# Opening of a hybrid SSD and attention block: x loads, tile scaling, order of first convolution products and last z units

## What was changed

The load of x tile 2 no longer waits for the first half of the z weights. Odd tiles are scaled on VectorE, even ones on ScalarE as before; the scaling of a tile is listed ahead of the next tile's statistics. The nine first products are taken block by block, no longer quarter by quarter. After the first block's fourth product, `ident(0)` and the last z unit of the first half are listed, then the rest of the first three blocks. In iterations 10 and 11 the z units are listed ahead of the transposes.

```diff
         h_, bh = hb[t % 2], B_hb[t % 2]
-        K.op("act", lambda e: e.activation(out=h_[:], in_=xt, func=AF.Copy, scale=rstd), r=[bx, B_stat[t]], w=[bh])
+        if t % 2:
+            K.op("dve", lambda e: e.tensor_scalar(out=h_[:], in0=xt, scalar1=rstd, scalar2=None, op0=ALU.mult),
+                 r=[bx, B_stat[t]], w=[bh])
+        else:
+            K.op("act", lambda e: e.activation(out=h_[:], in_=xt, func=AF.Copy, scale=rstd), r=[bx, B_stat[t]], w=[bh])
...
     a_load(1)
-    a_load(2, [B_wz0a])
+    a_load(2)
     a_load(3)
...
-    first9 = [(b, g) for g in range(3) for b in range(3)]
+    first9 = [(b, g) for b in range(3) for g in range(3)]
     for t in range(-1, NT):
-        if 0 <= t + 2 < NT and t >= 0:
-            a_stats(t + 2)
         if 0 <= t + 1 < NT:
             a_apply(t + 1)
             if t + 1 + NXB < NT:
                 a_load(t + 1 + NXB)
+        if 0 <= t + 2 < NT and t >= 0:
+            a_stats(t + 2)
         z_out()
...
+    proj_g(0, 3, "dve")
+    ident(0)
+    while zt:
+        z_unit(zt.pop(0), 0)
+    proj_g(1, 3, "act")
     while first9:
         proj_g(*first9.pop(0), "act")
-    for cbk in range(3):
-        proj_g(cbk, 3, "dve" if cbk == 0 else "act")
-        if cbk == 0:
-            while zt:
-                z_unit(zt.pop(0), 0)
+    proj_g(2, 3, "act")
...
-    ident(0)
     for i in range(12):
         taps(i)
...
+        if i >= 10:
+            z_units(3)
         if i >= 1:
             trans(i - 1)
             trans_evac(i - 1)
...
                 item_load(3)
-            z_units(3)
         silu(i)
```

## The computation

```python
h = rmsnorm(x, norm_pre)
proj = jnp.einsum('bld,de->ble', h, w_in)
z_ssd, xbc, dt_raw, q, k, v, z_sb, gates = jnp.split(proj, _split_points(), axis=-1)
xbc = lax.conv_general_dilated(xbc, conv_w[:, None, :], (1,), [(SSD_CONV - 1, 0)], ...) + conv_b
xbc = jax.nn.silu(xbc)
...
y = ssd_scan(xs, dt, a, bm, cm, d_skip)
y_ssd = jnp.einsum('ble,ed->bld', gated_group_rmsnorm(y, z_ssd, ssd_norm, SSD_GROUPS), w_ssd_proj)
o = stick_breaking(q, k, v)
y_sb = jnp.einsum('ble,ed->bld', o * jax.nn.silu(z_sb), w_sb_proj)
merged = g_ssd * y_ssd + g_sb * y_sb
return x + rmsnorm(jnp.einsum('bld,de->ble', merged, w_out), norm_post)
```

## The kernel as it stood

| | |
|---|---|
| median of 3 runs | 1361.33 us (1361.13 to 1363.32) |
| profiled execution, its own time | 1360.86 us |
| its span, slowest core | 1359.3 us (cores 1349.6 to 1359.3) |
| TensorE (PE) busy | 1264.1 us (93%) |
| VectorE (DVE) busy | 822.4 us (61%) |
| ScalarE (ACT) busy | 862.7 us (63%) |
| GpSimd (POOL) busy | 105.0 us (8%) |
| chain that ended last | PE 72%, ACT 15%, issue 6%, DMA 4%, DVE 2% |

### Profiler output for the unedited kernel

One profiled execution on the slowest core, in us unless ns is written; L12 is line 12 of the kernel. 1 busy time (PEld: TensorE's weight loads), 2 busy tenths in 40 slices (PEclk: granted clock), 3 DMA queues, 4 the chain that ended last, 5 costly groups with the idle time before them and its releaser, 6 DMA issues.

```text
span 1359.3 us, 23014 instructions; the slowest of 8 cores (1349.6 to 1359.3 us)
## 1 busy us (share of the span) xinstructions
PE 1264.1 (93%) x7236; PEld 517.8 (38%) x7236; DVE 822.4 (61%) x1381; ACT 862.7 (63%) x1086; POOL 105.0 (8%) x188
## 2 busy tenths in 40 slices
PE   2889999999999999999999999998779899999997
PEld 1444444333333333334333344332224344444443
DVE  1329884776876787687678768766632133333356
ACT  4726772888898888889888888987843212222232
POOL 2300010001000001000000000010010000100022
PEclk9999999999999999999999999998689899999999
DMA  8744556512222222122312111142029811271363
GB/s 215 161 81 74 96 104 120 135 38 50 66 54 69 47 69 54 58 58 48 74 36 65 37 59 42 38 105 58 16 50 208 176 16 16 18 92 16 124 217 155
DMA packets 119956, 109.35 MB, mean 80 GB/s; under 512 B 68256, under 2 KB 100384, under 8 KB 119840
## 3 DMA queue, kind: packets, MB, share of 16 engines
q1 hardware_dynamic: 67680, 83.51, 19.9%
q0 software_dynamic: 52160, 24.38, 15.5%
HBM read 103.81 MB, written 28.44 MB: 97 GB/s over the span
## 4 chain that ended last, share of the span: by engine, by line
PE 72%; ACT 15%; issue 6%; DMA 4%; DVE 2%; SPq 0%; ACTq 0%; POOL 0%; DVEq 0%; POOLq 0%
PE ps L311 16%; PE ps L1062 11%; ACT spF L1102 8%; PE ps L1050 8%; PE ps L1068 8%; PE ps L1123 5%; PE ps L396 4%; PE ps L1305 4%; PE ps L1274 4%; PE ps L1279 4%; PE ps L317 3%; ACT spD L1102 3%; PE ps L377 2%; DMA wst<-w_in 2%; DMA wz<-w_in 1%
## 5 line engine op out<-in xcount | busy, mean ns | idle before, releaser
L1102 ACT ACTIVATE wtb<-ps 128x1024 bf16<-128x1024 f32 (+2 forms) x320 | 283.7, 895 | 106.0 <-PE ps L1050 74.5
L311 PE MATMUL ps<-hT,wst 128*128 128x512 bf16 x1152 | 265.7, 386 | 14.3 <-DMA yn_feat<-ynst 6.4
L1050 PE MATMUL ps<-qT,kT 64*128 64x512 bf16 (+3 forms) x1280 | 212.6, 361 | 31.6 <-ACT spF L1102 12.4
L1102 ACT ACTIVATE spF<-ps 128x1024 bf16<-128x1024 f32 x192 | 182.8, 1027 | 3.2 <-PE ps L1050 2.9
L311 PEld LDWEIGHTS ps<-hT,wst 128*128 128x128 bf16 x1152 | 113.6, 99 | 155.1 <-issue 27.7
L396 PE MATMUL ps<-hT,wst 128*128 128x512 bf16 x512 | 155.2, 383 | 0.0
L1288 ACT ACTIVATE gs<-ps,bgate 128x512 f32<-128x512 f32 x64 | 44.0, 688 | 172.3 <-PE ps L311 143.2
L1068 PE MATMUL ps<-Ssum,cb 128*128 128x512 bf16 (+2 forms) x512 | 143.1, 361 | 0.0
L1291 DVE TENSOR_TENSOR tt<-ps,gs 128x512 f32<-128x512 f32 x64 | 44.3, 692 | 158.7 <-ACT gs L1288 158.7
L1050 PEld LDWEIGHTS ps<-qT,kT 64*128 64x128 bf16 x1280 | 56.0, 93 | 192.8 <-issue 188.3
L1087 DVE TENSOR_TENSOR Ssum<-Ssum,spF 128x1024 bf16<-128x1024 bf16 x168 | 115.6, 688 | 10.7 <-DVE Ssum L1087 5.0
(11 more groups left out here) (122 smaller groups left out, 1480.6 us busy)
## 6 DMA issues: line engine op xcount, KB each, us to landing
seg<-cs_rows SPq DMA_DIRECT2D x32, 512.0 KB, 3.7
wst<-w_in POOLq DMA_DIRECT2D x32, 256.0 KB, 5.3
wst<-w_in POOLq DMA_DIRECT2D x5, 1024.0 KB, 13.5
region<-x SPq DMA_DIRECT2D x8, 512.0 KB, 8.3
xmore<-x SPq DMA_DIRECT2D x8, 512.0 KB, 8.3
sz_rows<-zst SPq DMA_DIRECT2D x32, 128.0 KB, 5.1
xs_rows<-xst SPq DMA_DIRECT2D x16, 256.0 KB, 3.3
xsc<-xs_rows SPq DMA_DIRECT2D x16, 256.0 KB, 3.3
```

The costliest lines, as they stand in the source:

```text
L311: K.op("pe", lambda e, c=c: e.matmul(ps[bank][:], lhsT=wt[:, c, coff:coff + 128], rhs=hT[:, c, g * 512:(g + 1) * 512], start=(c == 0), sto ...
L1050: K.op("pe", lambda e, a_=a_, pr=pr: e.matmul(ps[b0 + a_][:, q0:512], lhsT=kT[par][pr, c * 128:(c + 1) * 128], rhs=qT[par][pr, qs:qs + nq] ...
L1102: K.op("act", lambda e: e.activation(out=dst, in_=psall[:, b0:b0 + 2, q0:512], func=fn), r=[B_ps[b0], B_ps[b0 + 1]], w=[bd])
```

## Timing with the edit

Faster: a run takes 0.79% less time than it did.

The changed kernel took 1351.46 us (median), the kernel before 1362.01 us in the runs beside it: ratio 0.9921, 95% interval 0.9907 to 0.9935, so 10.5 us less by the medians. The forecast was 1348.7 us, range 1343 to 1355, so the time lies inside it. Some executions on this chip run with one die at a lower granted clock; they are left out of every ratio here (nine of the twelve of the last experiment), and the trace of the last experiment fell into one of them, so that only its cores 2 to 7 are read (granted clock 1.00 in the stretch that matters).

A forecast was written before the change was run, and what follows sets the result against it. TensorE was taken to bound the first 220 us, its idle time being what can be won: 3.4 + 4.4 + 2.2 + 1.7 + 1.9 = 13.6 us, about 1 us of it lost to hand-overs, giving 1348.7 us, range 1343 to 1355.

The forecast's parts named there:

- Bank waits: Nine first products: block order rotates banks, so five waits of 0.94 or 0.84 us for evictions go; 4.4 us less.
- First convolution and the slow clock: First block's convolution: TensorE's 2.23 us wait goes; slow stretch from 100 us: half of 3.4 us, 1.7 us, won.
- Late z units: z units moved ahead of the last transposes fill the wait for a SiLU; 1.91 us less.
- Scaling on VectorE frees TensorE: Transposes, about 42 to 66 us: ScalarE limits; odd tiles scaled on VectorE leave TensorE the limit; 3.4 us less.
- Loads without the wait at no price: Loading x at the start without the wait gains zero, since the queues were full already.
- 1 us set aside for hand-overs: Taken off the summed gains: about 1 us of the 13.6 us expected to fall to hand-overs.

The follow-up runs named there:

- the last experiment: Changed kernel with six z output tiles, statistics listed ahead of scaling, and tile 15 alone scaled on ScalarE; 1340.06 to 1341.66 us, ratio 0.9869 to the kernel before.

## Looking back

### Why the prediction was right, and where one step failed

**The main cause.** The gain of 10.5 us is that of the products' order and the early start of the first convolution. With these two alone (they were not tried apart) the kernel came to the same ratio, 0.9921, as with the whole change; with the x loads, the scaling on VectorE and the listing order alone it became 0.28% slower (1366.44 us against 1362.95). In the traces, moving the late z units adds 1.9 us to the gain, and the front of the kernel (x loads, scaling, listing order) takes away 3.0 us: 1.7 us won up to the first z product, 4.65 us lost behind it. The times don't tell the remaining 1 us apart.

**Bank waits: right.** I counted 4.4 us for products that waited for the eviction of the one before in their bank. Four of those five waits, 3.46 us of idle time, lay between the transposes of the last x tile and the first dt product; that stretch became 4.10 us shorter, from 26.99 to 22.89 us, on every core read in which the nine first products came block by block. The other 0.64 us are in the products themselves: two in a row take 3.62 us, two with a wait between them 1.89 us each.

**First convolution and the slow clock: right in the sum.** I counted 2.2 us for TensorE's wait for the first block's convolution and 1.7 us for half of a slow stretch (granted clock 0.83 from 100 to 120 us), 3.9 in all. With the products' order and the early start alone the stretch from the first dt product to the first convolution transposes became 3.66 us shorter and the one from there to the first q and k product 0.94, 4.6 together; on core 1 TensorE was busy 20.00 of 20 us from 100 to 120 us at a granted clock of 1.00. That half of the slow stretch was near the mark is luck. On cores 2 and 3 all of it went, and the two stretches became 5.8 us shorter; on five other cores a slow stretch came near the end of the stage instead, behind a wait of 2.80 us (granted clock 0.86 from 186 to 198 us), and on two of these one of 0.83 around the dt products as well.

**Late z units: the right size, by luck.** 1.9 us were forecast as the SiLU's length on the chain, and 1.91 us is what the stretch up to the first q and k product differs by with and without them (99.51 and 101.42 us). But a wait stays: without the move TensorE idles 2.80 us for the convolution's SiLU, with it 1.91 us for the SiLU of a z product's bank, so the wait is only 0.89 us shorter. The rest is the slow stretch just named. The kernel without the move, and the changed kernel (core 0 of each):

```profile
187.36 1.79 PE L582 MATMUL ps<-cb,xcT 128*128 128x128 bf16 x16 [2.80 <-ACT xcT L571]
188.94 11.49 PE L317 MATMUL ps<-wz,hT 128*128 128x512 bf16 x48
```

```profile
196.85 1.89 PE L317 MATMUL ps<-wz,hT 128*128 128x512 bf16 x8 [1.91 <-ACT zst L550]
```

Behind the longer wait 48 z matmuls took 11.49 us (10.52 on that core of the kernel before), at a granted clock of 0.87 from 180 to 190 us. On the three cores without a slow stretch there the move brought 0.89 us, on the other five 2.5; the mean happens to be 1.9.

**Scaling on VectorE frees TensorE: wrong.** This was the step that failed. I read ScalarE as the limit of the loop over the x tiles, since it was busy 9.48 us of ten, and forecast 3.4 us less; the stretch from the first z product to the transposes of the last x tile became 3.14 us longer, from 39.26 to 42.40 us. What sets the period is a chain that goes round between the engines: transposes 0.61 us, z product 1.74, then on ScalarE that product's SiLU (0.49 us up to the next instruction), statistics 1.14 and scaling 1.04, with hand-overs 5.40 us for two tiles. The kernel before shows it too, in its chain of waits:

```profile
53.27 0.61 PE ps L515 x8
53.87 1.74 PE ps L317 x8
...
56.24 1.14 ACT junk L501 x2
57.38 1.05 ACT hb L512
...
58.67 0.61 PE ps L515 x8
```

58.67 - 53.27 = 5.40 us. ScalarE was idle for only 0.18 us in such a period, so its load was read rightly; but the scaling of only one of two tiles is in that chain, so the other's could be moved without a gain. With odd tiles on VectorE and the old listing order the period was 5.41 us; with the new one it was 5.10 or 5.45 us where none of the waits below lay in it.

**Three waits made it a loss.** They were not in my sum; each was seen to go by the edit that removes its reason. Two are new; the third, for a store, was there before on five of eight cores, with 0.24 to 1.81 us.

First, the statistics now come behind the scaling, so a tile's statistics are taken just ahead of its own scaling, and GpSimd stands between them. It issues three weight loads in a row at that point (changed kernel, GpSimd's timeline, core 0):

```profile
57.34 1.47 POOL L162 DMA_DIRECT2D wz<-w_in  x1
58.81 0.88 POOL L162 DMA_DIRECT2D wst<-w_in  x1
59.67 0.90 POOL L162 DMA_DIRECT2D wz<-w_in  x1
60.64 0.22 POOL L503 TENSOR_SCALAR stat<-stat 128x1 f32<-128x1 f32 x1
```

The statistics of tile 14 wait behind them, and TensorE 2.27 us for that tile. With the statistics listed first again the wait was gone on every core. The wait costs more than its length: on five of eight cores the granted clock fell behind it (to 0.83 on core 0), and from the transposes of tile 14 to those of tile 15 it took 9.08 us there, 7.39 on the other three. That is 1.1 us of the 3.14, as a mean of the cores. Second, VectorE keeps its listed order and evicts two products ahead of the scaling of tile 15 (its timeline, core 0):

```profile
68.92 0.69 DVE L325 COPY xraw<-ps 128x512 f32<-128x512 f32 x1 [8.35 <-PE ps L311]
70.65 0.69 DVE L325 COPY xraw<-ps 128x512 f32<-128x512 f32 x1 [1.03 <-PE ps L311]
71.26 0.74 DVE L513 TENSOR_SCALAR hb<-xmore,stat 128x1024 bf16<-128x1024 f32 x1
```

So TensorE waits 1.60 us for a tile whose statistics GpSimd had finished at 65.0 us; with that tile on ScalarE the wait went. Third, ScalarE's fifth SiLU waits for the store of the first z output, which is still on its way while x loads (ScalarE, core 6):

```profile
44.06 0.60 ACT L550 ACTIVATE zst<-ps 128x512 bf16<-128x512 f32 x1 [3.06 <-DMA sz_rows<-zst]
```

With six tiles for the z output in place of four the wait went on all cores and the stretch was 2.94 us shorter: 1.9 us of idle time, and most of the rest because the slow clock behind the 2.27 us wait came on one core in place of five. Whether the store waits longer because the kernel starts earlier or because the x loads come in another order was not tried. With all three waits out the stretch fell to 36.67 us (42.40 in the changed kernel) and the ratio to 0.9869.

**Loads without the wait at no price: wrong, to the good.** I priced them at zero. In the changed kernel the first z product starts 1.92 us earlier, at 28.15 us. The loads were not tried alone; but with all tiles back on ScalarE it started at 27.76 us and with the old listing order back at 28.43, so neither of these is needed for it. The z weights do hold the first z product now, to 28.5 us; before the change their first half had landed at 15.3 us, but the chain then passed to x, which came later still.

The errors cancel in part. The forecast was 12.6 us less (13.6, with 1 us set aside for hand-overs). The stretch of the tiles came out 7.5 us worse than forecast: 3.4 us and one bank wait of 0.94 us not won, 3.14 lost. Against that stand 1.9 us at the start, 1.5 more than counted behind the tiles, and the 1 us for hand-overs that was not needed. That makes 9.6 us up to the first attention product; the times differ by 10.5. So the total lies in its range partly by luck.

### What to carry to other kernels

Consecutive products into one bank waited for each eviction here (0.84 or 0.94 us); changing their order so that the banks rotate cost nothing and, with the earlier convolution, was worth all of this gain. An engine that is busy 95% of a loop isn't thereby its limit: follow the chain once round the loop before work is moved off that engine, and see whether the moved piece is in it. When work is moved to an engine with its own listed order, look at what stands ahead of it there (evictions that wait for products, loads being issued), and when a stage starts earlier, at the buffers whose stores are then still on their way.

### What the runs showed of the hardware that had not been expected

VectorE scaled a tile of 128x1024 f32 to bf16 in 0.753 us, where ScalarE takes 1.14; its two-input taps take 2.35 us for 2048 elements, 1.15 ns for each element against 0.74 in the scaling. The Trainium skill, page "VectorE: DVE Perf Modes", section "The perf-mode tier table", gives an fp32 tensor_scalar from SBUF twice the rate of an fp32 tensor_tensor; the trace agrees in kind, with 1.56 times for these two, though the taps are scalar_tensor_tensor, which that table does not list, and the scaling writes bf16.

The scaling on VectorE also held GpSimd up. Changed kernel, core 0, GpSimd's and then VectorE's timeline:

```profile
51.34 0.22 POOL L503 TENSOR_SCALAR stat<-stat 128x1 f32<-128x1 f32 x1 [2.44 <-ACT junk L501]
...
52.86 0.42 POOL L503 TENSOR_SCALAR stat<-stat 128x1 f32<-128x1 f32 x1 [0.58 <-ACT junk L501]
```

```profile
52.46 0.75 DVE L513 TENSOR_SCALAR hb<-region,stat 128x1024 bf16<-128x1024 f32 x1 [2.44 <-POOL stat L505]
```

The second of the two ran while VectorE scaled, and took 0.42 us instead of 0.22; with all tiles on ScalarE none of the sixteen took over 0.223 us. The first of the weight loads above, issued while VectorE scaled another tile, took 1.47 us against 0.95 with the scaling on ScalarE. The Trainium skill, page "SBUF — State Buffer", section "SBUF: two separate sides", says that VectorE in a two-port mode and GpSimd exclude each other at a shared port pair; the traces agree with that, by about 0.2 and 0.5 us in these two places.

A 128 KB store took from 1.7 to 10.3 us to land in one core's loop (changed kernel, core 0). The first, issued at 33 us, took 9.96; x was still loading then (DMA share 0.99 from 40 to 50 us, 0.19 from 50 to 60). That the loads are the reason was not tried.
